# Expert outputs added up in SBUF by VectorE instead of in four PSUM banks by TensorE

**Profile.** The page is one execution under the profiler, slowest core; times in us unless marked ns, Lnnn a source line. Parts: engine busy times, 40 slices in busy tenths (PEclk is TensorE's granted clock), DMA queues, the critical chain, the costliest instruction groups (busy, mean ns, idle before and its releaser), DMA issues.

```text
span 1353.3 us, 21007 instructions
## 1 busy us (share of the span) xinstructions
PE 1297.8 (96%) x7962; PEld 654.4 (48%) x7963; DVE 425.3 (31%) x1098; ACT 296.7 (22%) x471; POOL 9.3 (1%) x20
## 2 busy tenths in 40 slices
PE   4999999999999999999999999999999999999886
PEld 2788888878833433433433433333343343343332
DVE  1386897332711311221221131131131131131113
ACT  2252002321321221221221122122122122121212
POOL 0010000000000000000000000000000000000000
PEclk9899999999899999999999999999999999999999
DMA  9766488167389999999999999569999999999996
GB/s 312 261 207 201 136 270 275 68 258 266 156 319 417 417 418 418 417 417 418 418 418 418 418 418 417 207 242 419 418 418 395 420 417 417 417 418 418 418 418 251
DMA packets 130701, 468.62 MB, mean 346 GB/s; under 512 B 8800, under 2 KB 61168, under 8 KB 97776
## 3 DMA queue, kind: packets, MB, share of 16 engines
q1 hardware_dynamic: 127408, 460.39, 86.1%
q0 software_dynamic: 1648, 6.60, 1.3%
q10 hardware_dynamic: 1616, 1.23, 0.4%
HBM read 467.13 MB, written 1.05 MB: 346 GB/s over the span
## 4 chain that ended last, share of the span: by engine, by line
PE 71%; SPq 18%; DMA 8%; issue 2%; DVE 2%; ACT 1%; DVEq 0%; ACTq 0%
PE bank L1610 25%; SPq L305 17%; PE bank L1643 13%; PE bank L1193 12%; DMA ring<-in_w_gu 4%; PE bank L1593 4%; PE bank L1578 3%; PE bank L1512 2%; DMA ring<-in_w_ada 2%; DMA mod<-in_w_gu 2%; PE bank L1478 2%; PE bank L1624 2%; PE bank L1375 1%; PE bank L1633 1%; PE bank L1387 1%
## 5 line engine op out<-in xcount | busy, mean ns | idle before, releaser
L1610 PE MATMUL bank<-ring,oT 128*64 128x512 f32 x1792 | 396.1, 594 | 12.1 <-DMA ring<-in_w_gu 12.1
L1610 PEld LDWEIGHTS bank<-ring,oT 128*64 128x64 f32 x1792 | 126.5, 137 | 275.7 <-issue 239.7
L1140 DVE COPY gates<-bank 128x512 f32<-128x512 f32 x37 | 25.6, 692 | 654.8 <-PE bank L1610 654.8
L1643 PE MATMUL bank<-ring,oT 128*64 128x512 f32 x928 | 205.5, 595 | 0.0
L1193 PE MATMUL bank<-hT,ring 128*128 128x256 f32 x640 | 142.7, 380 | 0.6 <-PE bank L1193 0.6
L1193 PEld LDWEIGHTS bank<-hT,ring 128*128 128x128 f32 x640 | 120.3, 190 | 19.7 <-issue 4.1
L593 ACT ACTIVATE gates<-bank 128x512 f32<-128x512 f32 x37 | 22.1, 597 | 465.5 <-PE bank L1610 465.5
L1643 PEld LDWEIGHTS bank<-ring,oT 128*64 128x64 f32 x928 | 64.2, 137 | 120.6 <-issue 117.3
L1593 PE MATMUL bank<-gates 64*128 64x512 f32 x304 | 75.5, 615 | 0.7 <-ACT gates L602 0.7
L1578 PEld LDWEIGHTS bank<-cst,qkv 128*128 128x128 bf16 x1824 | 55.3, 98 | 31.1 <-issue 31.1
L1610 PE MATMUL bank<-mod,oT 128*64 128x512 f32 x288 | 65.7, 594 | 3.3 <-DMA mod<-in_w_gu 3.3
(11 more groups left out here) (314 smaller groups left out, 1072.7 us busy)
## 6 DMA issues: line engine op xcount, KB each, us to landing
ring<-in_w_gu SPq DMA_DIRECT2D x192, 1024.0 KB, 18.5
ring<-in_w_down SPq DMA_DIRECT2D x96, 1024.0 KB, 21.9
mod<-in_w_gu SPq DMA_DIRECT2D x32, 1024.0 KB, 19.4
ring<-in_w_ada SPq DMA_DIRECT2D x24, 1024.0 KB, 7.9
ring<-in_w_in SPq DMA_DIRECT2D x22, 1024.0 KB, 9.3
hT<-in_w_gu SPq DMA_DIRECT2D x16, 1024.0 KB, 20.0
rows<-in_w_gu SPq DMA_DIRECT2D x16, 1024.0 KB, 18.1
mod<-in_w_down SPq DMA_DIRECT2D x16, 1024.0 KB, 21.6
```

The costliest lines, as they stand in the source:

```text
L1610: ins = pe.matmul(B[n][64 * half:64 * half + 64, :], xg[:, u * SLOTS:(u + 1) * SLOTS], w[:, half * F + n * 512:half * F + (n + 1) * 512], ...
L1643: ins = pe.matmul(B[2][64 * half:64 * half + 64, :], actT[:, f * SLOTS:(f + 1) * SLOTS], w[:, (f % 2) * D + half * 512:(f % 2) * D + (half ...
```

**Starting point.**

| what | value |
|---|---|
| median of 3 runs | 1355.57 us (1355.23 to 1358.85) |
| the profiled execution, own time | 1355.57 us |
| its span | 1353.3 us |
| TensorE busy in the span | 1297.8 us (96%) |
| VectorE busy | 425.3 us (31%) |
| ScalarE busy | 296.7 us (22%) |
| HBM rate over the span, and in most of the loop | 346 GB/s, 417 to 418 GB/s |
| chain that ended last | PE 71%, SyncE's queue 18%, DMA 8% |
| granted clock of TensorE in the loop | 1.00 |

**Task.**

```python
def routed_moe(h, w_router, b_router, w_gu, b_gu, w_down, b_down):
    logits = (x @ w_router) + b_router
    top_val, top_idx = lax.top_k(logits, 4)
    top_w = jax.nn.softmax(top_val, axis=-1)
    ...
    def expert_block(args):                            # tokens of one expert
        gu = x[tok] @ w_gu[e] + b_gu[e]
        gate = jnp.minimum(gu[:, :D_FF], SWIGLU_LIMIT)
        up = jnp.clip(gu[:, D_FF:], -SWIGLU_LIMIT, SWIGLU_LIMIT)
        act = (up + 1) * gate * jax.nn.sigmoid(SWIGLU_ALPHA * gate)
        return act @ w_down[e] + b_down[e]
    ...
    y_rows = y_rows * row_w[:, None]
    out = jax.ops.segment_sum(y_rows, row_tok, num_segments=T)
    return out
# then x = x + gate_f * rmsnorm(out)
```

**Patch.** A job's scatter no longer adds to banks 4 to 7. Each of its four matmuls starts its bank anew (banks 6, 7, 0, 1), and VectorE adds each bank to a sum in SBUF (`acc`), inside the job, after each half of the activation. The matmuls contract over all 128 partitions in place of a row tile of 64: the selection `cab` holds zeros for the 64 partitions of the other column half, made by transposing overlapping windows of `swt` with zeros around the selection, so there are four transposes in place of two and the copy of `cab` is 512 wide in place of 256. The bias rows go through banks 2, 4, 5 and 6 into `acc` before the loop, one token tile of them ahead of the first gather. The second half's gate and up transposes go to bank 5 in place of 0, and the down projection to bank 4 in place of 2. Each job waits, before it writes banks 0 and 1, for the additions of the job before. After the loop the squares and the product with the gain read `acc`.

```diff
@@ -41,7 +41,8 @@
 DN_UNITS = KF // 2
 UPE = GU_UNITS + DN_UNITS
 RING = 16
-OUT_BANK = 4
+ROW_BANK = (6, 7, 0, 1)
+BIAS_BANK = (2, 4, 5, 6)
 GROUP = 4
 LAPS = GROUP * UPE // RING
 OWN = 12
@@ -187,14 +188,15 @@
 
 
         hb = qkv[:, :].bitcast(BF16).rearrange("p (s t d) -> p s t d", s=3, t=NT)
+        acc = gv[0]
         ffn = gv[1]
         gus = ffn[:, 0:1024]
         ysb = ffn[:, 1024:1536]
-        cab = ffn[:, 1536:1536 + NT * P]
+        cab = ffn[:, 1536:2048]
         xg = oT[:, 0:512]
         actT = oT[:, 512:1024]
         tg, tu, ts = zT[:, 384:896], oT[:, 1024:1536], oT[:, 1536:2048]
-        swt = zT[:, 0:NT * P]
+        swt = zT[:, 0:2 * 192]
         bgu = mbx[:, 0:2 * F // P * NE]
         rt = zT[:, 384:1024]
         bdn = mbx[:, 2 * D:3 * D]
@@ -210,8 +212,8 @@
             cum_a cum_v tr_ps ktok gcb_ps dt_v dt_a egb_a bb_ps kk_ps lt_v qk_v l_ps t1_v a_ps m_v x_ps tt_v
             uw_ps uw_a ws_ps vn_v o_ps o_a st_ps s_v ro_a ro_v ot_ps oa_v rope_v sc_ps mx_v p_a pn_v pt_ps
             pt_a ob_ps ob_a mod_a mod_v ya_ps ya_v mix_ps mix_a mix_q xss hss hb0 xsr x1 h2 hb1 h2t_ps h2t lg_ps lg_v ex_a
-            sel_v pos_ps pos_v cnt_v jt_ps oh_v job_ps tab_v zero_b selg gat xg_a gu_a gu_v
-            trn g_rdy sg_rdy act_v ctr c_a y_a sc fss fsr fo out_d vch ach scratch_dead bgu_in
+            sel_v pos_ps pos_v cnt_v jt_ps oh_v job_ps tab_v y0_ps zero_b selg gat xg_a gu_a gu_v
+            trn g_rdy sg_rdy act_v ctr c_a y_a sc accd fss fsr fgain fo out_d vch ach scratch_dead bgu_in
             const2_in selw ktv""".split()
         s = {n: sem(n) for n in names}
         landed = [sem(f"landed{i}") for i in range(RING)]
@@ -597,18 +599,18 @@
                     act.wait_ge(s["g_rdy"], 2 * j + q + 1)
                     act.activation(ts[:, q * 256:(q + 1) * 256], tg[:, q * 256:(q + 1) * 256], ACT.Sigmoid, scale=ALPHA).then_inc(s["sg_rdy"], 1)
                 act.wait_ge(s["ctr"], j + 2)
-                act.activation(cab, B[3][:, 0:NT * P], ACT.Copy).then_inc(s["c_a"], 1)
+                act.activation(cab, B[3][:, :], ACT.Copy).then_inc(s["c_a"], 1)
                 act.wait_ge(used[UPE - 1], j + 1)
-                act.activation(ysb, B[2][:, :], ACT.Copy).then_inc(s["y_a"], 1)
+                act.activation(ysb, B[4][:, :], ACT.Copy).then_inc(s["y_a"], 1)
 
 
             act.activation(mstat[:, 0:1], const("ones")[:, 0:1], ACT.Sqrt).then_inc(s["ach"], 1)
-            for i in range(2 * NT):
-                act.wait_ge(s["sc"], i + 1)
-                act.activation(qkv[:, i * 512:(i + 1) * 512], B[OUT_BANK + i][:, :], ACT.Square,
-                               accum_out=ssum[:, 8 + i:9 + i]).then_inc(s["fss"], 1)
+            for t in range(NT):
+                act.wait_ge(s["accd"], 4 * J + (6 + 2 * t))
+                act.activation(qkv[:, t * D:(t + 1) * D], acc[:, t * D:(t + 1) * D], ACT.Square,
+                               accum_out=ssum[:, 8 + t:9 + t]).then_inc(s["fss"], 1)
             act.wait_ge(s["fsr"], 1)
-            act.activation(rsc[:, 8:10], ssum[:, 14:16], ACT.Sqrt).then_inc(s["fss"], 1)
+            act.activation(rsc[:, 8:10], ssum[:, 10:12], ACT.Sqrt).then_inc(s["fss"], 1)
 
 
         @block.vector
@@ -1085,7 +1087,6 @@
                 chain(v.scalar_tensor_tensor(out=posj[:, t * JC:(t + 1) * JC], in0=const("iota"), scalar=-float(SLOTS),
                                              in1=B[7][:, 128 + t * JC:128 + (t + 1) * JC], op0=ALU.mult, op1=ALU.add))
             slot_row = const("slot")
-            slot_twice = slot_row.rearrange("p (a x) -> p a x", a=1).broadcast_to([P, 2, SLOTS])
             settle()
 
             def gather_select(j):
@@ -1101,15 +1102,21 @@
 
             dve.sem_inc(s["gu_v"], 1)
             dve.sem_inc(s["act_v"], 2)
+            dve.sem_inc(s["accd"], 4)
+            chain(v.memset(swt, 0.0))
             chain(v.memset(ysb, 0.0))
             v.memset(cab, 0.0).then_inc(s["cnt_v"], 1)
 
+            dve.wait_ge(s["y0_ps"], 1)
+            dve.wait_ge(s["h2t_ps"], 4)
+            for i in range(4):
+                chain(v.tensor_copy(acc[:, i * 512:(i + 1) * 512], B[BIAS_BANK[i]][:, :]))
             dve.wait_ge(s["tab_v"], 1)
             J = dve.value_load(table[0:1, NE:NE + 1], min_val=NE, max_val=MAXJ)
             dve.wait_ge(s["bgu_in"], 16)
             settle()
             before_loop = done[0]
-            PER = 10
+            PER = 12
             with dve.Fori(0, J) as j:
                 done[0] = 0
 
@@ -1131,8 +1138,8 @@
 
                 dve.wait_ge(s["ctr"], j + 1)
                 for t in range(NT):
-                    ins = v.tensor_scalar(swt[:, t * P:(t + 1) * P].rearrange("p (a x) -> p a x", a=2), slot_twice,
-                                          posj[:, bass.ds(j + t * JC, 1)], posj[:, bass.ds(j + (2 + t) * JC, 1)], ALU.is_equal, ALU.mult)
+                    ins = v.tensor_scalar(swt[:, t * 192 + SLOTS:t * 192 + 2 * SLOTS], slot_row, posj[:, bass.ds(j + t * JC, 1)],
+                                          posj[:, bass.ds(j + (2 + t) * JC, 1)], ALU.is_equal, ALU.mult)
                     if t == 0:
                         chain_j(ins)
                 ins.then_inc(s["selw"], 1)
@@ -1140,7 +1147,7 @@
                 v.tensor_copy(gus[:, 512:1024], B[1][:, :]).then_inc(s["gu_v"], 1)
                 bias = bgu.rearrange("p (c e) -> p c e", e=NE)
                 for q in range(2):
-                    bt = B[(2, 0)[q]][:, :].rearrange("p (c x) -> p c x", c=4)
+                    bt = B[(2, 5)[q]][:, :].rearrange("p (c x) -> p c x", c=4)
                     gq, uq, sq = (x[:, q * 256:(q + 1) * 256] for x in (tg, tu, ts))
                     g3, u3 = (x.rearrange("p (c x) -> p c x", c=4) for x in (gq, uq))
                     dve.wait_ge(s["trn"], 2 * j + q + 1)
@@ -1157,32 +1164,33 @@
                     settle_j()
                     dve.wait_ge(s["sg_rdy"], 2 * j + q + 3)
                     v.tensor_tensor(actT[:, q * 256:(q + 1) * 256], uq, sq, ALU.mult).then_inc(s["act_v"], 1)
-                assert done[0] == PER
-
-            done[0] = 0
-
-            def settle_end():
-                dve.wait_ge(s["vch"], J * PER + (before_loop + done[0]))
-
-            def gained(i):
-                dve.wait_ge(s["fss"], i + 1)
-                chain(v.tensor_tensor(gv[0][:, i * 512:(i + 1) * 512], B[OUT_BANK + i][:, :], GF[:, (i % 2) * 512:(i % 2 + 1) * 512], ALU.mult))
-
-            for i in range(3):
-                gained(i)
-            dve.wait_ge(s["fss"], 4)
-            chain(v.tensor_reduce(ssum[:, 12:14], ssum[:, 8:12].rearrange("p (t n) -> p t n", t=NT), AX.X, ALU.add))
-            settle_end()
-            root_arg(ssum[:, 14:16], ssum[:, 12:14], 1.0 / D, EPS).then_inc(s["fsr"], 1)
-            gained(3)
-            dve.wait_ge(s["fss"], 5)
+
+                    for i in (2 * q, 2 * q + 1):
+                        dve.wait_ge(s["sc"], 4 * j + i + 1)
+                        dve.wait_ge(s["accd"], 4 * j + i + 4)
+                        a = acc[:, i * 512:(i + 1) * 512]
+                        v.tensor_tensor(a, a, B[ROW_BANK[i]][:, :], ALU.add).then_inc(s["accd"], 1)
+                for _ in range(PER - done[0]):
+                    chain_j(v.engine_nop())
+
+            for t in range(NT):
+                for i in (2 * t, 2 * t + 1):
+                    dve.wait_ge(s["sc"], 4 * J + (i + 1))
+                    a = acc[:, i * 512:(i + 1) * 512]
+                    v.tensor_tensor(a, a, B[ROW_BANK[i]][:, :], ALU.add).then_inc(s["accd"], 1)
+                a = slice(t * D, (t + 1) * D)
+                dve.wait_ge(s["accd"], 4 * J + (6 + 2 * t))
+                v.tensor_tensor(ffn[:, a], acc[:, a], GF, ALU.mult).then_inc(s["fgain"], 1)
+            dve.wait_ge(s["fss"], 2)
+            root_arg(ssum[:, 10:12], ssum[:, 8:10], 1.0 / D, EPS).then_inc(s["fsr"], 1)
+            dve.wait_ge(s["fss"], 3)
             v.reciprocal(rsc[:, 10:12], rsc[:, 8:10]).then_inc(s["fsr"], 1)
             dve.wait_ge(s["fsr"], 2)
-            settle_end()
+            dve.wait_ge(s["fgain"], NT)
             for t in range(NT):
                 for q in range(2):
                     a = slice(t * D + q * 512, t * D + (q + 1) * 512)
-                    v.scalar_tensor_tensor(out=xs[:, a], in0=gv[0][:, a], scalar=rsc[:, 10 + t:11 + t], in1=xs[:, a],
+                    v.scalar_tensor_tensor(out=xs[:, a], in0=ffn[:, a], scalar=rsc[:, 10 + t:11 + t], in1=xs[:, a],
                                            op0=ALU.mult, op1=ALU.add).then_inc(s["fo"], 1)
 
 
@@ -1568,7 +1576,8 @@
 
             def bias_rows(t):
                 for n in range(2):
-                    pe.matmul(B[OUT_BANK + 2 * t + n][:, :], ffn[:, S + t * P:S + (t + 1) * P], bdn[:, n * 512:(n + 1) * 512], start=True, stop=False)
+                    ins = pe.matmul(B[BIAS_BANK[2 * t + n]][:, :], ffn[:, S + t * P:S + (t + 1) * P], bdn[:, n * 512:(n + 1) * 512], start=True, stop=True)
```

(34 more changed lines are left out.)

**Predicted.** TensorE's jobs (25.44 us each) nearly tie with the weight stream. 70 us more TensorE work, less 24.8 us of waiting, leaves 45.5; plus 3 at the end, less 1 at the start: about +48, so 1403 us (1396 to 1411).

**Outcome.** The edit cost 2.9% of the run time.

The changed kernel takes 1396.16 us (1393.88 to 1397.85) against 1356.11 us for the kernel before, a ratio of 1.029 (95% interval 1.0276 to 1.0303).

The account below looks back on a forecast made before the run.

Parts of the forecast that it names:

- TensorE's added work per job: In each of 37 jobs: full-height scatter adds about 1.7 us, two more transposes about 0.2 us; 70 us in all.
- The part hidden by the weight stream: In the loop: TensorE's 24.8 us of waiting for weights absorbs that much added work, leaving 45.5 us.
- The additions on VectorE: Four per job, about 0.6 us each, on a mostly idle engine; done during the down projection, so charged nothing.
- The end and the start: After the loop about 3 us more; ahead of it about 1 us less, as half the bias matmuls fill a wait.
- The rival outcome: Full-height loop matmuls add under 0.6 us per job, waiting swallows it, time stays 1356 us; chance within 0.3%: 0.02.

**Why the prediction was right in its cause and wrong in its size.**

**The cause was right.** The prediction said that the scatter's matmuls at full height lengthen TensorE's work in every job, that VectorE's additions cost nothing in the loop, and that TensorE's waiting for weights hides a part. The kernel became 40 us slower because the scatter's four matmuls, which ran in pairs in two row tiles of 64 and took 1.92 us, run one after another at full height and take 3.44 us, in each of 37 jobs on the busiest engine. With the scatter and its selection alone put back in row tiles, and VectorE still adding in SBUF, the kernel took 1356.27 us, the time of before. With full height alone and the sum left in PSUM it took 1396.51 us. The Trainium skill, TensorEngine Tiling (Array Packing), section Theoretical Speedup, gives up to 2x for a small dimension of at most 64; here it is 3.44 / 1.92 = 1.8x for the scatter.

**The step that failed is the size of TensorE's added work per job.** The prediction took 1.9 us: 3.68 us for four full-height matmuls ahead of the loop less 1.99 us for the tiled scatter, and 0.2 us for two more transposes. By the period, the time from one job to the next, it is 1.59 us (27.036 - 25.45), which over 37 jobs makes 58.7 us where 70 were written down. Two things were missed.

- The same four matmuls take 3.60 us in the loop, not 3.68, and the two more transposes 0.16 us, not 0.2 (0.60 less 0.44). With these durations the sum is 1.77 us. Why the matmuls ahead of the loop take 0.08 us longer stays open.
- The groups around the scatter got cheaper: the other 0.19 us. Where the next group has another tile shape, the traces show an overlap of 0.07 us with it; where it has the same shape, 0.16 to 0.17 us. Before, the shape changed from 128*128 to 64*128 and back around each scatter (391.27 + 1.07 - 392.27 = 0.07 us, and 392.27 + 1.99 - 394.19 = 0.07 us). Afterwards it stays 128*128 at both borders (390.62 + 1.07 - 391.52 = 0.17 us, and 391.52 + 3.60 - 394.96 = 0.16 us). So the two shape changes had cost about 0.1 us each in every job, and the eight transposes ahead of the scatter went from 1.00 to 0.90 us from start to start. This follows the height of the scatter and not the additions: the transposes take 1.00 us in the changed kernel with the scatter back in row tiles, and 0.91 us in the kernel of before with the scatter at full height.

The Trainium skill, TensorEngine Tiling (Array Packing), section Key Properties, says that changing the tiling mode drains TensorE. The traces agree with this by those 0.1 us for a change of shape; a drain itself is not seen in them. Distances between starts would not have mended the sum by themselves: the matmuls ahead of the loop give 375.98 - 372.37 = 3.61 us, less 1.92 again 1.69, because they are 0.08 us longer there and a change of tile shape follows them.

**The part hidden by the weight stream was put slightly too high.** The prediction let all 24.8 us of TensorE's waiting absorb added work. In the changed kernel 4.1 us are left, so 20.4 us of 24.5 were absorbed. With half of each weight load left out, neither kernel waits, and they are 61.1 us apart (1329.62 and 1390.71 us) in place of 40; 1.4 us of that lie ahead of the loop. The rest of the added work isn't absorbed because of where it lies. SyncE's timeline shows the last long hold of its queue, which ends at the start of the second line, in the kernel of before and then in the changed one:

```profile
1017.35 9.26 SPq L305 DMA_DIRECT2D ring<-in_w_gu  x4
1044.65 0.34 SPq L305 DMA_DIRECT2D hT<-in_w_gu  x1
```
```profile
1046.50 7.05 SPq L307 DMA_DIRECT2D ring<-in_w_gu  x4
1080.36 0.34 SPq L307 DMA_DIRECT2D hT<-in_w_gu  x1
```

The queue stands still until TensorE frees a slot, at 1044.65 us before and at 1080.36 us after, 35.7 us later. From there it is 297.7 us to the copy that follows the last down projection before, and 299.7 us after. That last stretch is paced by the weights in both kernels, whose loads run at 401 to 418 GB/s there, so slower jobs add only 2 us to it: of the 17.4 us of added work in the last 11 jobs (11 x 1.586), 15.6 us went into TensorE's waiting, which shrank from 19.7 to 4.1 us. The 26 jobs ahead of the release add 41.2 us (26 x 1.586). They could use only the 4.8 us of waiting in the two long periods between 528.94 and 737.39 us, and started 0.7 us earlier; what is left is the 35.7 us of the later release.

**The additions on VectorE were rightly charged with nothing inside the loop.** They are 101 us of work (148 of 684 ns), and the profile of the changed kernel shows TensorE waiting in the loop for weights alone. Cut to one column each, they left the time at 1395.64 us. The room is not large. With the scatter in row tiles, and so with a shorter job, the additions delay the second half of the activation to the moment when the down projection needs it, and some jobs take up to 0.1 us longer.

**The end and the start came out near the forecast:** 2.1 us more at the end (3 forecast), mostly because the additions stand ahead of the squares and the products with the gain (with the scatter in row tiles 1.9 us of it stay, with full height and no additions 0.6 us), and the first job's matmuls began 0.7 us earlier (1 forecast), at 375.32 us in place of 375.98. Put together, the terms as measured give 58.7 - 20.4 + 2.1 - 0.7 = 39.7 us. The oversized work of TensorE (11.6 us too much) was partly cancelled by the oversized absorption (4.4 us too much), which is luck, and with 0.6 us more for the end and the start the forecast stood at 48 us.

The rival outcome, that full-height matmuls cost under 0.6 us more per job and the waiting swallows it all, was far off: the added work, 58.7 us, is 2.4 times all the waiting there was. And even 0.6 us per job would not have vanished: as an estimate from where the waiting lay, 26 x 0.6 = 15.6 us would have come ahead of the release, against 4.8 us of waiting there, so some 10 us would have stayed.

**What to carry to other kernels.**

Price a group of matmuls in a stream by the distance from its first start to the next group's first start, take it from a place with the same neighbours, and look also at the groups around it: here each change of tile shape cost about 0.1 us. Where a data stream and an engine are nearly in balance, find the last point at which each holds the other up: work added ahead of the stream's last stop is paid, less the waiting that lay ahead of it, and the waiting behind it can hide only work added behind it. Half-height operands are worth running as two row tiles on a bound engine (1.92 us in place of 3.44 for this scatter), and where the sum is kept, in PSUM or on an idle VectorE, mattered little beside that: about 2 us, at the end of the kernel.

**What the runs showed that was not expected.**

- Two groups of matmuls overlap by 0.16 to 0.17 us where the tile shape stays and by 0.07 us where it changes. So the eight transposes ahead of the scatter take 0.10 us less (0.90 us from start to start, 1.00 before) when the scatter behind them runs at full height, and a tiled scatter saves 0.19 us less per job than its own duration says.
- VectorE's 148 additions, 101 us of work, cost nothing that can be measured: with them and the tiled scatter the ratio to the kernel of before is 1.000 (0.999 to 1.0009). About 2 us more at the end of the kernel are partly given back ahead of it in that run, where the last copy of the loop comes 0.6 us earlier (1341.80 us, 1342.38 before).
